# A key projection rebuilt as seven half-block products, with sums on a second elementwise engine

**Trace summary.** How to read it: one execution, slowest core, us unless ns; L and a number is a source line. 1 busy time by engine, 2 the same in 40 slices (tenths; PEclk the granted TensorE clock), 3 DMA queues, 4 the chain that set the end, 5 groups by cost and what they waited for, 6 DMA issues and landing times.

```text
span 1102.8 us, 12757 instructions
## 1 busy us (share of the span) xinstructions
PE 1047.2 (95%) x5412; PEld 503.2 (46%) x5412; DVE 293.6 (27%) x608; ACT 129.8 (12%) x241; POOL 9.6 (1%) x17
## 2 busy tenths in 40 slices
PE   9999999999999999999999988989898979998896
PEld 8999996634433443344342422433243324332332
DVE  5677888420302121121111111211103020202022
ACT  2212350310000001001000100001000100000012
POOL 2000000000000000000000000000000000000000
PEclk9999999999999999999999999999999999999999
DMA  9974377899999999999999999999999999999996
GB/s 340 399 317 153 131 292 304 336 427 428 437 427 431 432 434 428 433 435 429 433 433 431 429 433 435 429 433 434 431 429 433 434 428 435 434 428 431 426 426 255
DMA packets 26654, 438.16 MB, mean 397 GB/s; under 512 B 4992, under 2 KB 6272, under 8 KB 9472
## 3 DMA queue, kind: packets, MB, share of 16 engines
q1 hardware_dynamic: 26048, 435.05, 93.1%
q10 hardware_dynamic: 576, 2.69, 0.6%
HBM read 436.28 MB, written 1.05 MB: 397 GB/s over the span
## 4 chain that ended last, share of the span: by engine, by line
PE 62%; DMA 35%; DVE 1%; issue 1%; ACT 0%; another core or an unknown queue 0%; DVEq 0%; SPq 0%
DMA ring<-in_experts 35%; PE ps L2021 24%; PE ps L2070 12%; PE ps L1592 6%; PE ps L1931 3%; PE ps L2079 3%; PE ps L1766 2%; PE ps L1831 2%; PE ps L1587 2%; PE ps L1637 1%; PE ps L1572 1%; PE ps L2059 1%; PE ps L1940 1%; ACT region_va L842 0%
## 5 line engine op out<-in xcount | busy, mean ns | idle before, releaser
L2021 PE MATMUL ps<-ring,xT 128*64 128x512 f32 x2044 | 458.4, 604 | 26.2 <-DMA ring<-in_experts 26.2
L2021 PEld LDWEIGHTS ps<-ring,xT 128*64 128x64 f32 x2044 | 144.2, 139 | 312.9 <-issue 281.5
L2070 PE MATMUL ps<-ring,region_va 128*64 128x512 f32 x1024 | 229.8, 599 | 20.0 <-ACT region_va L842 10.7
L2070 PEld LDWEIGHTS ps<-ring,region_va 128*64 128x64 f32 x1024 | 73.3, 137 | 154.7 <-issue 128.0
L1481 DVE TENSOR_SCALAR g<-ps 128x1024 f32<-128x1024 f32 x16 | 19.6, 1224 | 348.4 <-PE ps L2021 342.6
L1592 PE MATMUL ps<-ring 128*128 128x128 f32 x672 | 77.0, 276 | 0.1
L1592 PEld LDWEIGHTS ps<-ring 128*128 128x128 f32 x672 | 75.8, 192 | 0.9 <-DVE ring L961 0.3
L1427 DVE TENSOR_TENSOR xT<-ps,g_ffn 128x512 f32<-128x512 f32 x30 | 20.7, 691 | 191.0 <-PE ps L1931 191.0
L1503 DVE TENSOR_SCALAR region_va<-ps 128x512 f32<-128x512 f32 x32 | 22.1, 691 | 181.2 <-PE ps L2021 181.2
L1931 PEld LDWEIGHTS ps<-sel,x 128*128 128x128 f32 x480 | 55.4, 192 | 9.5 <-issue 9.5
L2079 PE MATMUL ps<-g,g_T 128*128 128x512 f32 x128 | 59.2, 605 | 0.0
(11 more groups left out here) (267 smaller groups left out, 546.5 us busy)
## 6 DMA issues: line engine op xcount, KB each, us to landing
ring<-in_experts SPq DMA_DIRECT2D x77, 4096.0 KB, 46.3
ring<-in_experts SPq DMA_DIRECT2D x28, 2048.0 KB, 12.4
ring<-in_head SPq DMA_DIRECT2D x13, 2048.0 KB, 12.8
ring<-in_experts SPq DMA_DIRECT2D x13, 1024.0 KB, 8.6
ring<-in_first SPq DMA_DIRECT2D x7, 384.0 KB, 6.6
ring<-in_experts SPq DMA_DIRECT2D x5, 512.0 KB, 8.8
ring<-in_experts ACTq DMA_DIRECT2D x2, 1024.0 KB, 9.8
ring<-in_experts SPq DMA_DIRECT2D x1, 1536.0 KB, 6.8
```

The costliest lines, as they stand in the source:

```text
L2021: last = mm(bank(banks + half)[rows, :], xT[:, 2 * m + c, rows], weights[:, k], start=False, stop=m == 3 and c == 1, skip_group_check=True)
L2070: last = mm(bank(first + half)[rows, :], hTm[:, 2 * m + c, rows], w[:, c, half, k], start=m == 0 and c == 0, stop=m == 3 and c == 1, skip_ ...
```

**Timings so far.**

| what | value |
|---|---|
| device time, median of 3 runs | 1104.78 us (1104.24 to 1105.2) |
| profiled execution | 1104.63 us |
| its span, first to last instruction | 1102.8 us |
| TensorE busy | 1047.2 us (95%) |
| VectorE busy | 293.6 us (27%) |
| ScalarE busy | 129.8 us (12%) |
| GpSimd busy | 9.6 us (1%) |
| read from memory | 436.28 MB, mean 397 GB/s over the span |
| chain that ended last | TensorE 62%, DMA 35% |

**Task.**

```python
h = rms_norm(x, norm_mix_g[l])
proj = h @ w_in[l]
qa, ka, va, qb, kb, vb, ga, gb = jnp.split(proj, split_points, axis=-1)
...
ya = diff_attention(qa, ka, va, lam, lambda_init, da_subln_g[l]) @ w_da_out[l]
yb = stick_breaking_attention(qb.reshape(b, s, SB_HEADS, SB_HEAD_DIM),
                              kb.reshape(b, s, SB_HEADS, SB_HEAD_DIM),
                              vb.reshape(b, s, SB_HEADS, SB_HEAD_DIM)) @ w_sb_out[l]
mix = jax.nn.sigmoid(ga) * ya + jax.nn.sigmoid(gb) * yb
x = x + mix @ w_o[l]
```

**Change tried.** KB joins the list of seven-product steps, as its first. Its activations are blocks of `hg`, not of `hT`. GpSimd makes their four sums, after `hg_ready` (the first two) and after QB's step (the other two, which are written where QB's weights lay). The weight sums of KB are VectorE's, as in the other steps. The keys come out unnormalised, and VectorE scales them in place by `inv_rms` during VB. The reciprocal, `hT` and the sums from `hT` move to the midst of VectorE's work for KB, the eviction of QB to the midst of VB, and the small operations for `lambda` behind it. ScalarE's exponential goes behind the copies of KB and VB. TensorE's first scores wait for both evictions, where the eviction of KB used to hold a product of VB. All later steps move one place up in the list, with their order kept.

```diff
-SEVEN = [VB, QA, KA, VA, GA0, GA1, GB0, GB1]
+SEVEN = [KB, VB, QA, KA, VA, GA0, GA1, GB0, GB1]
...
+        def token_blocks(of):
+            return [of[:, 4 * c:4 * c + 4, a * P:(a + 1) * P] for a in range(NT) for c in range(2)]
...
-            pool.wait_ge(h_ready, 2)
+            keys = Steps(pool, key_sums)
+            a11, a12, a21, a22 = token_blocks(hg)
+            pool.wait_ge(hg_ready, KC)
+            keys.step(nc.gpsimd.tensor_tensor(a_sum1, a21, a22, ALU.add))
+            keys.settle()
+            keys.step(nc.gpsimd.tensor_tensor(a_sum2, a_sum1, a11, ALU.subtract))
+            pool.wait_ge(step_done, QB + 1)
+            keys.step(nc.gpsimd.tensor_tensor(a_sum3, a11, a21, ALU.subtract))
+            keys.settle()
+            keys.step(nc.gpsimd.tensor_tensor(a_sum4, a12, a_sum2, ALU.subtract))
...
+            seven_copies(0)
+            seven_copies(1)
             act.wait_ge(lam_dot, 2)
             nc.scalar.activation(lam4[:, 2:4], lam4[:, 0:2], ACT.Exp).then_inc(lam_exp, 1)
...
             block_sums(0)
             later_sums(0)
-            wait_step(KB)
-            nc.vector.scalar_tensor_tensor(out=kbT, in0=bank(2, 2).rearrange("p (j t) -> p j t", j=4), scalar=1.0,
-                                           in1=inv_rms.unsqueeze(1).to_broadcast([P, 4, T]), op0=ALU.mult,
-                                           op1=ALU.mult).then_inc(evac[KB], 1)
             add_second(0)
-            block_sums(1)
+            dve.wait_ge(rooted, 1)
+            own.step(nc.vector.reciprocal(inv_rms, roots))
+            own.settle()
+            dve.wait_ge(hg_ready, KC)
+            for b in range(2):
+                nc.vector.tensor_tensor(hT[:, 4 * b:4 * b + 4, :], hg[:, 4 * b:4 * b + 4, :],
+                                        inv_rms.unsqueeze(1).to_broadcast([P, 4, T]), ALU.mult).then_inc(h_ready, 1)
             add_fourth(0)
             add_fifth(0)
+            a11, a12, a21, a22 = token_blocks(hT)
+            dve.wait_ge(h_ready, 2)
+            dve.wait_ge(key_sums, 4)
+            own.step(nc.vector.tensor_tensor(a_sum1, a21, a22, ALU.add))
+            own.settle()
+            own.step(nc.vector.tensor_tensor(a_sum2, a_sum1, a11, ALU.subtract))
+            nc.vector.tensor_tensor(a_sum3, a11, a21, ALU.subtract).then_inc(a_sums, 1)
             add_sixth(0)
+            block_sums(1)
+            add_last(0)
+            own.settle()
+            nc.vector.tensor_tensor(a_sum4, a12, a_sum2, ALU.subtract).then_inc(a_sums, 1)
             later_sums(1)
-            add_last(0)
+            add_second(1)
+            nc.vector.scalar_tensor_tensor(out=qbT, in0=bank(4, 4).rearrange("p (j n) -> p j n", j=4)[:, :, 0:T],
+                                           scalar=Q_SCALE, in1=inv_rms.unsqueeze(1).to_broadcast([P, 4, T]),
+                                           op0=ALU.mult, op1=ALU.mult).then_inc(evac[QB], 1)
+            add_fourth(1)
+            dve.wait_ge(seven_left, 1)
+            dve.wait_ge(seven_read, 5)
+            nc.vector.tensor_tensor(kbT, kbT, inv_rms.unsqueeze(1).to_broadcast([P, 4, T]),
+                                    ALU.mult).then_inc(evac[KB], 1)
+            add_fifth(1)
+            block_sums(2)
+            add_sixth(1)
+            dve.wait_ge(ld_vectors, 16 * 6)
+            for k in range(2):
+                nc.vector.tensor_tensor_reduce(
+                    out=r_w[:, 2048 + k * HD:2048 + (k + 1) * HD], in0=lam_in[:, 2 * k * HD:(2 * k + 1) * HD],
+                    in1=lam_in[:, (2 * k + 1) * HD:(2 * k + 2) * HD], scale=1.0, scalar=0.0, op0=ALU.mult, op1=ALU.add,
+                    accum_out=lam4[:, k:k + 1]).then_inc(lam_dot, 1)
+            later_sums(2)
+            add_last(1)
+            dve.wait_ge(lam_exp, 1)
+            own.step(nc.vector.tensor_tensor(lamv[:, 0:1], lam4[:, 2:3], lam4[:, 3:4], ALU.subtract))
+            own.step(nc.vector.tensor_scalar(g_sub8, g_sub[:, :], 1.0 - LAMBDA_INIT, None, ALU.mult))
+            own.settle()
+            own.step(nc.vector.tensor_scalar(lamv[:, 1:2], lamv[:, 0:1], LAMBDA_INIT, -1.0, ALU.add, ALU.mult))
+            own.settle()
...
             stick_gaps(0)
-            add_second(1)
+            add_second(2)
             stick_scan(0, range(4))
-            add_fourth(1)
-            add_fifth(1)
-            stick_weights(0)
-            block_sums(2)
-            add_sixth(1)
-            add_last(1)
-            later_sums(2)
-            add_second(2)
-            block_sums(3)
             add_fourth(2)
...
-            def project_keys():
-                wait_slot(KB)
-                w = slot(HEAD_SLOT[KB], KC, W512)
-                for j in range(4):
-                    for c in range(KC):
-                        last = mm(bank(2 + j // 2)[:, (j % 2) * T:(j % 2 + 1) * T], w[:, c, j * P:(j + 1) * P],
-                                  hg[:, c, :], start=c == 0, stop=c == KC - 1)
-                last.then_inc(step_done, 1)
...
-                a11, a12, a21, a22 = (hT[:, 4 * c:4 * c + 4, a * P:(a + 1) * P] for a in range(NT) for c in range(2))
+                a11, a12, a21, a22 = token_blocks(hT if k else hg)
+                def sums_ready(n):
+                    if k:
+                        pe.wait_ge(a_sums, 2 if n == 4 else 1)
+                    else:
+                        pe.wait_ge(key_sums, n)
...
                 if k:
                     pe.wait_ge(seven_left, k)
+                    pe.wait_ge(h_ready, 2)
                 else:
-                    pe.wait_ge(h_ready, 2)
+                    pe.wait_ge(hg_ready, KC)
+                    pe.wait_ge(rooted, 1)
                 product(0, a11, b11, True).then_inc(seven_done, 1)
-                pe.wait_ge(a_sums, 1)
+                sums_ready(2)
                 pe.wait_ge(b_sums, 4 * k + 2)
                 product(1, a_sum2, b_sum2, True).then_inc(seven_done, 1)
                 if after_first:
...
+                sums_ready(3)
...
-                if k == 0:
-                    pe.wait_ge(evac[KB], 1)
...
+                sums_ready(4)
...
-            project_keys()
             project(0)
+            project(1)
+            pe.wait_ge(evac[QB], 1)
+            pe.wait_ge(evac[KB], 1)
             stick_scores(0)
-            project(1)
+            project(2)
             stick_turn(0)
-            project(2)
```

More of the change, by code:

```diff
@@ L676, in _ @@
             seven_copies(0)
+            seven_copies(1)
+            act.wait_ge(lam_dot, 2)
+            nc.scalar.activation(lam4[:, 2:4], lam4[:, 0:2], ACT.Exp).then_inc(lam_exp, 1)
             def stick_shares(g):
@@ L700, in _ @@
             stick_shares(0)
-            seven_second_copy(1)
+            seven_second_copy(2)
             stick_turned(0)
-            seven_copies(2)
+            seven_copies(3)
             stick_out(0)
-            seven_copies(3)
+            seven_copies(4)
             stick_shares(1)
@@ L1078, in _ @@
             add_last(3)
-            rotate(KA, 1.0)
+            dve.wait_ge(ld_bias3, 16 * 12)
+            rotate(QA, Q_SCALE)
             add_second(4)
@@ L1084, in _ @@
             add_fifth(4)
-            stick_scan(1, range(2))
+            stick_gaps(1)
             add_sixth(4)
@@ L1088, in _ @@
             add_last(4)
-            stick_scan(1, range(2, 4))
+            rotate(KA, 1.0)
             add_second(5)
-            stick_weights(1)
+            block_sums(6)
             add_fourth(5)
             add_fifth(5)
-            block_sums(6)
+            stick_scan(1, range(2))
             add_sixth(5)
@@ L1098, in _ @@
             add_last(5)
+            stick_scan(1, range(2, 4))
+            add_second(6)
+            stick_weights(1)
+            add_fourth(6)
+            add_fifth(6)
+            block_sums(7)
+            add_sixth(6)
+            later_sums(7)
+            add_last(6)
             dve.wait_ge(sb_ev, 2)
@@ L1142, in diff_weights @@
                     last.then_inc(da_w, 1)
-            add_second(6)
+            add_second(7)
             diff_max(range(0, 4))
-            add_fourth(6)
-            block_sums(7)
-            add_fifth(6)
+            add_fourth(7)
+            block_sums(8)
+            add_fifth(7)
             diff_weights((0,))
-            add_sixth(6)
-            later_sums(7)
-            add_last(6)
+            add_sixth(7)
+            later_sums(8)
+            add_last(7)
             diff_max(range(4, 8))
-            add_second(7)
+            add_second(8)
             diff_weights((1,))
@@ L1157, in _ @@
             nc.vector.tensor_tensor(s_sum2, s22, s12, ALU.subtract).then_inc(half_sums, 1)
-            add_fourth(7)
+            add_fourth(8)
             diff_weights((2,))
-            add_fifth(7)
-            add_sixth(7)
+            add_fifth(8)
+            add_sixth(8)
             diff_weights((3,))
-            add_last(7)
+            add_last(8)
             dve.wait_ge(slot_loaded[HEAD_SLOT[11]], 16 * 2)
@@ L1688, in second_scores @@
```

(13 more changed lines are left out.)

35 lines of the change are left out of this document (13 added, 22 removed).

**Predicted.** TensorE's unbroken chain was taken to bound the first 60 us, carried to the end by full DMA engines. Keys -1.30, hold +1.61 and waits +1.3 gave +1.6 us: 1106.3 us, own range 1105.3 to 1107.4, whole range 1103.4 to 1108.2.

**Outcome.** Change in run time: +0.14%.

The changed kernel takes 1106.22 us (median of 22 runs, 1105.23 to 1107.62); the kernel before, 1104.78 (22 runs). The ratio is 1.0014 with a 95% interval of 1.0008 to 1.002: 1.44 us slower, where 1.6 was forecast, and inside the 2.2 us named there. The sum came out right by luck, with two of its terms far off in opposite directions.

What follows compares the result with a forecast made beforehand.

Steps and rivals of the forecast that it cites:

- The chain and the carry: TensorE bounds the first 60 us; a delay or gain there moves the end one to one, with no cost later.
- Its own signs: Trace signs named beforehand, such as TensorE idle over 1 us before the mean-square matmul; a step's stop over 1 us means wrong.
- Keys, -1.30: Keys on TensorE: seven products taking 12.51 us replace 64 matmuls taking 13.81, saving 1.30 us.
- The hold, +1.61: At the start, GpSimd's two sums block VectorE's mean-square additions for 0.88 each, delaying the keys 1.61 us; bounds 0 to 2.2.
- the slack of 0.15: Before the mean-square matmul, VectorE's result could come 0.15 us later without delaying TensorE; subtracted from 1.76.
- The four waits: VectorE's fuller order makes TensorE wait 0.6 in keys, 0.3 twice in values, 0.3 in next queries; 1.3 less the earlier 0.2.
- The next queries' third product, 0.3: The third product after the scores waits 0.3 us for ScalarE's first copy, the sigmoid starting 2.05 behind the scores.
- 1.28 more: Alternative for the next queries: the sigmoid table loads only after the gap columns open, adding 1.28 us.
- A: Rival: no hold at the start, as GpSimd reads between VectorE's accesses; 1105.0 us, chance 0.17.
- B: Rival: whole key saving, no hold and no wait but the earlier 0.19; 1103.5 us, chance 0.09.
- C: Rival: each GpSimd sum at the start holds VectorE longer, the whole 1.16 us; 1106.9 us, chance 0.14.
- D: Rival: TensorE's clock drops to half after waiting 1.6 us near 16 us, costing 1.7; 1108.0 us, chance 0.08.

Runs made afterwards that it cites:

- e11: Second run of one program: changed kernel, gap columns earlier, GpSimd's first two sums in four pieces, bias split after key scaling; 1104.32 us, 0.9996 of the kernel before.
- e7: Changed kernel with gap columns earlier and GpSimd memsets in place of its four sums (keys then wrong); 1103.97 us, 0.9993 of the kernel before.
- e1: Changed kernel with the two waits ahead of ScalarE's first sigmoid swapped, gap columns first and scores second; 1104.77 us, 1.0001 of the kernel before.
- e2: Changed kernel with VectorE's two gap memsets moved earlier, behind the fifth addition of the values' step; 1104.86 us, 1.0001 of the kernel before.
- e10: Changed kernel with gap columns earlier, first two sums whole, GpSimd's bias split kept until the keys are scaled; 1104.26 us, 0.9997 of the kernel before.
- e4: Kernel before with only GpSimd's first two sums added, their results unused; 1105.33 us, 1.0003 of the kernel before.
- e5: Changed kernel with gap columns earlier and GpSimd's first two sums in four pieces of 128 columns; 1104.67 us, 1.0001 of the kernel before.
- e9: First run of one program: changed kernel, gap columns earlier, GpSimd's first two sums in four pieces, bias split after key scaling; 1103.87 us, 0.9994 of the kernel before.
- e3: Changed kernel with GpSimd's first two sums also waiting for VectorE's mean-square additions; 1107.12 us, 1.0019 of the kernel before.
- e8: Kernel before with its gap memsets moved earlier, behind the fifth addition of the values' step; 1104.84 us, 1.0 of the kernel before.

**Why the prediction was right, and where its steps were not.**

**The chain and the carry: right.** No cost behind 60 us; +1.62 at the transposes, +1.49 at the last block.

**Its own signs.** The key step (12.88), the addition of about 1.2 (1.38) and the transposes (60.89) came near what was named. TensorE was not idle for over 1 us before the mean-square matmul (0.25), the sigmoid came 3.1 behind the scores and not 2, and one sign of being wrong came true: a stop over 1 us, in the next queries.

**Keys, -1.30: right.** Free of VectorE the step takes 31.68 - 19.18 = 12.50 in e11, for the forecast of 12.51.

**The hold, +1.61: mechanism right, size off.** On VectorE it is 2.02, nearer to the upper bound than to the 0.88 a sum that was taken. The Trainium skill, "SBUF — State Buffer", section Who interferes with whom, calls this contention an exclusive lock; here VectorE resumes 0.14 before GpSimd's first record ends (1.38 - 0.42 after 12.60 is 13.56, against 13.70), so nearly the whole instruction. The same section of the Trainium skill says that a GpSimd instruction which only writes SBUF doesn't contend with such a VectorE instruction; e7 agrees, with 0.42 beside a memset. What failed is the slack of 0.15: it was read from one execution with the latest landing of the input (12.79; 11.61 to 12.69 in the other twelve profiles) and a first step without slow matmuls (11.49). In the profiles of kernels with the whole hold TensorE waited 0.25 (after), 0.17 (e1), 0.64 (e2), 0.82 (e10), and in e4 for no time that the row shows. Counted from the end of the 52 matmuls to the start of the keys, beside the 2.86 of before (19.16 - 16.30), the hold cost 0.49 in after (19.81 - 16.46), 0.41 in e1, 0.88 in e2, 1.06 in e10 and 0.25 in e4, and not 1.61. On medians the two sums alone cost 0.6 (e4), and cutting them into pieces gave 0.2 back (e5).

**The four waits.** The keys' sixth product waited 0.30 for 0.6, the values' two products 0.17 and 0.16 for 0.3 each. By the stages they cost a little more, 0.38 in the keys (12.88 - 12.50) and 0.44 in the values, where the weights of the second product load 0.55 late for its 0.17. The first is the bias parts': with them later it is gone (e9, e10, e11).

**The next queries' third product, 0.3: the step that failed.** It waited 1.20 (1.39 at its weight load). The forecast had the sigmoids' table load go ahead of the last wait, as the exponential's does, and kept "1.28 more" as the alternative; that alternative is what happened, and e1 alone removes 1.45. The earlier trace rows could have told: the load at 46.66 has the gap columns (L1010) as what ended the idle time before it, and these are written at 46.52, about when the scores end. Two waits ending together looked like either. The exponential has a single wait, so it was no twin.

**The sum, +1.6: right by two errors,** which in the table are -0.96 at the start and +1.36 at the next queries; that they cancel is luck. On the medians the runs take it apart as 1.4 for the load (e1, e2), 0.2 for the whole sums at the start (e2 to e5) and 0.6 for the bias parts beside VectorE (e2 to e10; e5 to 1104.1, the mean of e9 and e11): 2.1 or 2.2 in all; the last two are smaller than the intervals, and while the traces show these waits, the medians don't show their price. The changed kernel without them would thus be 0.7 faster than 1104.78, and e9 and e11 were 0.71 and 0.15 faster beside their own runs of before. Why that is less than the 1.30, and than the 1.00 of e11's head, stays open: 0.29 is in the values (31.68 to 44.15 is 12.47, for 12.18), with the late weights of e11 above, and the rest is no larger than the 0.87 by which one program's start differs between executions, by TensorE's first matmuls.

**Rivals.** A (no hold) is wrong, the profiles of five kernels (after, e1, e2, e4, e10) show holds of 2.01 to 2.03 in all. B (whole saving) is what e11's head comes near, not the changed kernel. C (longer holds) is about right on VectorE, with 0.96 and 1.06, which didn't reach TensorE in full. (That it would mean slower from 1.0 a sum on doesn't follow from its own figures: even 1.16 a sum gave 1106.9, below the 1107.0.) D (the clock falling after the wait) did not happen: the waits were at most 0.82 at the start and 1.20 later, the granted clock in windows of 1 us from 15 to 19 and from 50 to 56 after is 1.00, and 12 matmuls behind the wait of 0.82 in e10 take 2.75, as before.

**What to carry to other kernels.**

Work put on an idle engine isn't free where it shares something with the busy one: look at when the other engine is full, and which of its results ends a wait; moved to where VectorE was full, the same sums cost more (e3). When a wait is moved past a table load or another instruction that the program inserts, read in the trace which event released that very instruction, and take as its model only one with the same number of waits. A slack read from one execution is worth no more than the scatter of what it is measured between, here the landing of the input and the pace of TensorE's first matmuls; a term that rests on it needs that scatter in its bounds.

**What the runs showed of the hardware.**

- Of two semaphore waits ahead of a ScalarE instruction, a table load of 1.28 us follows the one written last and precedes the other (47.19 in e1, released by TensorE; 48.73 after and 43.54 in e8, released by VectorE).
- GpSimd's sum of 128x512 in float32 holds a two-input VectorE addition for 0.95 to 1.07 us (after, e1, e3), for 0.70 where the sum had begun before it (e3, 17.56); its memset of the same size holds it for nothing (e7).
- TensorE's first step took 11.49 us for 52 matmuls in one execution and 12.23 in another of the same program: in the slower one the first starts lie 0.427 us apart, then 0.216, and the change falls where the trace's record of the granted clock begins (6.49 in e9). A window ahead of that record shows 1.00 all the same.
